# Two-block transformer stack: the order of ScalarE's and VectorE's work where layers of the second block meet, and at its gate

### What does this kernel compute?

```python
for i in range(DEPTH):                       # DEPTH = 2
    h = rms_norm_2(x, norm_g[i])
    proj = h @ w_in[i]                       # 1024 x 4096
    rq, rk, rv, rz, mq, mk, mv, mz = jnp.split(proj, cuts, axis=-1)
    ...                                      # retention and block attention, gated by rz and mz
    y = jnp.concatenate([r_out, m_out], axis=-1).astype(x.dtype) @ w_out[i]
    x = x + y
    gate = jax.nn.sigmoid((rms_norm_2(x) @ w_ple_gate[i]).astype(f32))
    e = rms_norm_2(p[i] @ w_ple[i], ple_norm_g[i]).astype(f32)
    x = x + (gate * e).astype(x.dtype)
```

### What does the change do?

Only the order of instructions on ScalarE and VectorE changes; no work is added or dropped, and TensorE's order stays. It applies in both layers of the second block, in two places.

At a layer's start VectorE adds quarter 1 ahead of weighing quarter 0, and makes the low part of weight chunk 1 ahead of weighing quarter 2 and adding quarter 3. ScalarE squares quarters 0 and 1 and makes the high part of chunk 1 ahead of the sigmoid of quarter 3 (second layer).

At the gate the sum of squares is finished one chunk earlier, and the root, its reciprocal and the normalising of the embedding are done behind the split of chunk `GATE_AT + 2`, not behind that of `GATE_AT + 3`.

```diff
--- before, ScalarE, a layer's start
                 if l:
                     gate_sigmoid(l - 1, 0)
                     gate_sigmoid(l - 1, 1)
-                    start2_to_high(l, 0)
+                start2_to_high(l, 0)
+                if l:
                     gate_sigmoid(l - 1, 2)
-                    start2_to_high(l, 1)
+                start2_to_high(l, 1)
+                start2_squared(l, 0)
+                start2_squared(l, 1)
+                split2_high(l, 1)
+                if l:
                     gate_sigmoid(l - 1, 3)
-                    split2_high(l, 1)
-                    start2_to_high(l, 2)
-                    start2_squared(l, 0)
-                    start2_squared(l, 1)
-                else:
-                    start2_to_high(l, 0)
-                    start2_to_high(l, 1)
-                    start2_squared(l, 0)
-                    start2_squared(l, 1)
-                    split2_high(l, 1)
-                    start2_to_high(l, 2)
+                start2_to_high(l, 2)
                 start2_to_high(l, 3)
--- ScalarE, the gate
                     if c == GATE_AT + 1:
                         gate_to_high(l, 3)
-                    if c == GATE_AT + 2:
                         act.wait_ge(ffn_h.sem, ffn_h.at(L + l, 4))
                         squared_quarter(2)
                         squared_quarter(3).then_inc(ffn_squared.sem, 1)
-                    if c == GATE_AT + 3:
+                    if c == GATE_AT + 2:
                         nc.scalar.activation(ple_ss, ple_ss, ACT.Sqrt, bias=eps2, scale=1.0 / D).then_inc(ple_root.sem, 1)
--- VectorE, a layer's start
                 start2_add(l, 0)
+                start2_add(l, 1)
                 dve.wait_ge(par_loaded, (l + L + 1) * 16)
                 chain.then(dve, tt(gains, par[:, C_NG:C_NG + KD], par[:, C_FG:C_FG + KD], ALU.mult))
                 start2_weigh(l, 0)
-                start2_add(l, 1)
                 start2_low(l, 0)
                 start2_weigh(l, 1)
                 start2_add(l, 2)
                 start2_low(l, 1)
+                split2_low(l, 1)
+                start2_weigh(l, 2)
                 start2_add(l, 3)
-                start2_weigh(l, 2)
-                split2_low(l, 1)
                 start2_low(l, 2)
--- VectorE, the gate
                     if c == GATE_AT + 1:
                         gate_low(l, 3)
-                    if c == GATE_AT + 2:
                         dve.wait_ge(ffn_squared.sem, ffn_squared.at(L + l, 1))
                         tt(ssum, squares4[:, 0:2], squares4[:, 2:4], ALU.add).then_inc(ffn_sum.sem, 1)
-                    if c == GATE_AT + 3:
+                    if c == GATE_AT + 2:
                         dve.wait_ge(ffn_root.sem, ffn_root.at(L + l, 1))
                         nc.vector.reciprocal(rinv_g, ssum).then_inc(ffn_rinv.sem, 1)
```

### Where does the old version spend its time?

One profiled execution on the slowest core, in us unless ns is written; L12 is line 12 of the kernel. 1 busy time (PEld: TensorE's weight loads), 2 busy tenths in 40 slices (PEclk: granted clock), 3 DMA queues, 4 the chain that ended last, 5 costly groups with the idle time before them and its releaser, 6 DMA issues.

```text
span 1604.4 us, 21086 instructions
## 1 busy us (share of the span) xinstructions
PE 1566.8 (98%) x8014; PEld 1321.3 (82%) x8014; DVE 1021.8 (64%) x1290; ACT 876.7 (55%) x1077; POOL 27.9 (2%) x20
## 2 busy tenths in 40 slices
PE   7999999999999999999999999999999999999998
PEld 6888888788778888888888878877888888888887
DVE  6968875556565553687886564566454575677575
ACT  5756666554454443576666645435444365566564
POOL 0000000000000000000000000000000000000000
PEclk9999999999999999999999999999999999999999
DMA  7434444444355555444344534445545564445432
GB/s 259 149 141 158 142 147 157 158 146 147 128 207 194 184 173 196 159 158 158 132 138 153 181 132 145 144 165 185 186 175 195 211 230 166 149 164 202 177 135 77
DMA packets 39161, 264.80 MB, mean 165 GB/s; under 512 B 4343, under 2 KB 5016, under 8 KB 8344
## 3 DMA queue, kind: packets, MB, share of 16 engines
q1 hardware_dynamic: 37816, 260.63, 45.9%
q10 hardware_dynamic: 1248, 2.83, 0.5%
HBM read 261.61 MB, written 1.84 MB: 164 GB/s over the span
## 4 chain that ended last, share of the span: by engine, by line
PE 83%; DVE 6%; issue 5%; ACT 5%; DMA 0%; ACTq 0%; DVEq 0%
PE ps L571 22%; PE ps L573 22%; PE ps L572 22%; PE ps L576 4%; ACT w_high L1099 3%; PE ps L849 2%; PE ps L851 2%; PE ps L850 2%; PE ps L703 2%; DVE scratch L1533 2%; DVE w_low L1533 1%; DVE conv L1620 1%; PE ps L737 1%; PE ps L676 0%; PE ps L678 0%
## 5 line engine op out<-in xcount | busy, mean ns | idle before, releaser
L1533 DVE TENSOR_TENSOR w_low<-w_raw,w_high 128x2048 fp32r<-128x2048 f32 (+1 forms) x248 | 559.4, 2257 | 481.3 <-ACT w_high L1099 406.3
L1099 ACT ACTIVATE w_high<-w_raw 128x2048 fp32r<-128x2048 f32 (+1 forms) x198 | 372.6, 1883 | 361.2 <-PE ps L573 348.4
L571 PE MATMUL ps<-w_high,u_high 128*128 128x512 f32 x1376 | 551.1, 401 | 2.2 <-DVE w_low L1533 2.2
L573 PE MATMUL ps<-w_high,u_low 128*128 128x512 f32 x1376 | 538.4, 391 | 0.0
L572 PE MATMUL ps<-w_low,u_high 128*128 128x512 f32 x1376 | 537.0, 390 | 0.0
L571 PEld LDWEIGHTS ps<-w_high,u_high 128*128 128x128 f32 x1376 | 259.4, 188 | 56.5 <-DVE w_low L1533 4.4
L573 PEld LDWEIGHTS ps<-w_high,u_low 128*128 128x128 f32 x1376 | 258.7, 188 | 55.4
L572 PEld LDWEIGHTS ps<-w_low,u_high 128*128 128x128 f32 x1376 | 259.5, 189 | 52.4 <-issue 1.9
L571 PE MATMUL ps<-w_high,b_high 128*128 128x512 f32 x384 | 152.4, 397 | 1.9 <-issue 1.9
L573 PE MATMUL ps<-w_high,b_low 128*128 128x512 f32 x384 | 149.9, 390 | 0.0
L572 PE MATMUL ps<-w_low,b_high 128*128 128x512 f32 x384 | 149.6, 390 | 0.0
(11 more groups left out here) (234 smaller groups left out, 1420.8 us busy)
## 6 DMA issues: line engine op xcount, KB each, us to landing
w_raw<-in_stream SPq DMA_DIRECT2D x240, 1024.0 KB, 4.8
w_raw<-in_stream SPq DMA_DIRECT2D x8, 512.0 KB, 3.3
h<-in_x SPq DMA_DIRECT2D x4, 256.0 KB, 5.8
ple_gain<-in_ple_g ACTq DMA_DIRECT2D x2, 512.0 KB, 5.5
out<-h SPq DMA_DIRECT2D x4, 256.0 KB, 2.0
par<-in_pars SPq DMA_DIRECT2D x3, 269.0 KB, 4.8
scratch<-in_const SPq DMA_DIRECT2D x1, 768.0 KB, 7.2
rev<-scratch ACTq DMA_DIRECT2D x1, 768.0 KB, 3.6
```

What stands on the lines that cost most here:

```text
L571: nc.tensor.matmul(o, hi, whi, start=start, stop=False, **kw)
L573: return nc.tensor.matmul(o, lo, whi, start=False, stop=stop, **kw)
L1099: nc.scalar.activation(WH[:, c % RING, 0:n], W[:, c % RING, 0:n], ACT.Copy).then_inc(high_ready, 1)
L1533: return nc.vector.tensor_tensor(out=o, in0=a, in1=b, op=op)
```

### How fast was the old version?

| what | before |
|---|---|
| time, median of 3 runs | 1606.43 us (1605.61 to 1607.82) |
| profiled execution: its own time / its span | 1606.43 us / 1604.4 us |
| TensorE (PE) busy | 1566.8 us, 98% of the span |
| VectorE (DVE) busy | 1021.8 us, 64% |
| ScalarE (ACT) busy | 876.7 us, 55% |
| share of the chain that ended last: PE / DVE / issue / ACT | 83% / 6% / 5% / 5% |
| mean granted TensorE clock | 0.998 |

### Did it help?

Slower: a run takes 1.0% more time than it did.

The changed kernel takes 1622.95 us (median of 4 runs, 1622.84 to 1623.05) against 1606.02 us (the kernel before, median of 4; the experiments compare with 15 runs of it, median 1606.31): a ratio of 1.0105, 95% interval 1.0093 to 1.0117. It is 16.9 us slower, beyond the predicted range.

A forecast was written before the change was run, and what follows sets the result against it. The prediction took TensorE to bound the second block: gate stalls 5.4 us plus layer-start stalls 2.3 and 3.3, less a 0.4 us wait, made 10.6 us more, giving 1617.0 us, range 1613.0 to 1620.5.

The forecast's parts named there:

- The direction: Whole kernel: predicted to get slower, by 0.66%; chances slower 0.93, same 0.05, faster 0.02.
- the four places: Second block, both layers: TensorE stalls at each gate (2.7 us each) and each layer's start (2.3 and 3.3 us).
- the sum: Second block: 5.4 + 2.3 + 3.3 - 0.4 = 10.6 us lost, as each stall stays.
- The way named as the strongest to end not slower: Gate and layers' starts: stalls vanish, only a 0.4 us wait goes, 1606.0 us; chance of same 0.05.
- the stall at the gate: Gate, both layers: last chunk's low part ends 2.95 us later, so TensorE waits 2.7 us, 5.4 us together.
- those at the layers' starts: Layers' starts: TensorE waits for quarter 3, added later, 2.3 us in the first layer and 3.3 us in the second.
- one wait of 0.4 us: Border of the two layers: TensorE's wait for `h`, which the change aims near, goes and wins back 0.4 us.
- one path: Gate: 2.48 us normalising, two reciprocals and two earlier squares delay the last low part by an estimated 2.95 us.
- the 0.25 us of slack: Gate, before the change: last chunk's low part ends at 1429.46 us, TensorE starts the pair of chunks at 1429.71.

### Why was the prediction wrong?

The direction, the four places and the length of the waits were right; the sum lacked the price of the lower clock that followed them. The way named as the strongest to end not slower, that TensorE needs neither the pair's second low part nor quarter 3 so early, did not come about: in the first layer it waited 2.69 us for the one and 2.15 us for the other.

**The main cause.** The new order makes TensorE, which bounds the second block, wait in four places, 10.8 us in all against 0.9 before. Behind each of the four waits the granted clock was at 0.50 for about 3.4 us. From the start of the second block to the end the changed kernel takes 17.0 us more: 9.9 us of waits, and 7.1 us that go with the lower clock (four stretches of 3.4 us at half speed lose 6.8 us).

**The waits, point by point.** The prediction put the stall at the gate at 2.7 us in each layer; 2.69 and 2.71 were measured. It put those at the layers' starts at 2.3 and 3.3 us; 2.15 and 3.25 were measured. It let one wait of 0.4 us go, at the border of the layers, and a second of 0.5 us went too. The 0.4 us wait went with the change at the gate and stayed, at 0.39 us, where only the layers' starts were reordered; the 0.5 us wait went with the layers' starts. The waits come to 9.9 us more, against 10.6 predicted.

**The step that failed** is the sum, which took each stall at its length alone and TensorE's rate as fixed; the slower matmuls behind the stalls stood in it at nothing, and they came to about 7 us. After a stall of 2.69 us the matmuls started 0.43 us apart in place of 0.23 for about eight of them. With the four waits filled by matmuls that nobody reads, the granted clock stayed at 1.00 in those places of the profile and the kernel took 1619.14 us in place of 1622.95, although VectorE and ScalarE finished no sooner. The price could have been read ahead: in the profile before, the first block has a wait of 2.20 us (for ScalarE, until 77.58 us) with this behind it:
```profile
77.58 1.06 PE L576 MATMUL ps<-con,conv 128*128 128x128 f32 x8 [2.20 <-ACT scratch L1217]
78.40 0.47 PE L571 MATMUL ps<-w_high,u_high 128*128 128x512 f32 x1
78.72 0.49 PE L572 MATMUL ps<-w_low,u_high 128*128 128x512 f32 x1
79.00 0.63 PE L573 MATMUL ps<-w_high,u_low 128*128 128x512 f32 x1
79.43 0.63 PE L571 MATMUL ps<-w_high,u_high 128*128 128x512 f32 x1
```
These are rows of PE's timeline; the last two start 0.43 us apart. A wait of 1.95 us, until 944.55 us, also has a granted clock of 0.50 behind it (946 to 948 us). So of the five waits of 1.95 to 2.20 us that this block has behind its first 20 us, two show the price. The line of the clock on the page of the profile, at 40 us to a slice, shows no dip there. The Trainium skill, page "TensorE: Matmul & The Clock Gate", section "What's actually happening", says that a gate sets the array's clock to 1.2 or 2.4 GHz by how busy the engine has been; the two levels agree with the 0.50 and 1.00 of this trace.

**What the prediction left out at the gate.** The prediction put the gate's wait down to one path: 2.48 us of normalising ahead of the last chunk's low part on VectorE, and two squares ahead of the third chunk's high part on ScalarE. The changed kernel's rows bear this path out: VectorE idles 1.46 us for that high part, in place of 0.30, and then runs without a gap through the normalising to the last low part. But a second path ends nearly as late. With the gate alone reordered and the normalising put back, TensorE still waited 1.44 us of the 2.69, and the kernel took 1609.61 us, so taking the normalising away saves only 1.25 us of the wait. The rest comes from ScalarE, whose table load (1.28 us) and root now stand ahead of the last high part. In the kernel before they stood behind it:
```profile
1425.23 1.91 ACT L1311 ACTIVATE w_high<-w_raw 128x2048 fp32r<-128x2048 f32 x1
1427.15 1.28 ACT L1488 ACT_TABLE_LOAD   x1
```
With the normalising put back, table load and root lie between the two high parts for 1.68 us (1426.54 to 1428.22); less the 0.25 us of slack that is 1.43 us, and 1.44 was measured. In the changed kernel the last high part was done 1.1 us after the normalising had started, so for these 1.1 us VectorE would have had to wait anyway. The Trainium skill, page "TensorE: Matmul & The Clock Gate", section "Architectural detail: the array is 16× 32×32, not 1× 128×128", says that ScalarE and VectorE take their queues strictly in order. The trace agrees: the last low part started 1.30 us after its high part was done, right behind the normalising.

**How far the cause is settled.** With the starts alone reordered the kernel took 1611.91 us, with the gate alone 1612.79. The long waits of the two, 10.4 us, add up to nearly the 10.8 us of the changed kernel; the slow stretches don't, since in each of the two profiles only one of two waits was followed by the lower clock, against four of four in the changed kernel. That idling brings the clock down at these places is shown by filling it, in one profile: four of four places held, where six of the eight unfilled waits of 2.15 to 3.25 us in the second block were followed by the lower clock. Why one wait of 2.7 us is followed by the lower clock and another isn't stays open.

### What carries over to other kernels?

When the bounding engine has almost no idle time, look at the work that was just in time before anything is moved ahead of it: here 0.25 us of slack met about 3 us of moved work. Follow a moved instruction on both engines of a producer chain, because the step that comes last may be held by the other one. For a wait of TensorE of about two microseconds or more, add to its length the slow matmuls that may follow, some 1.7 us in this kernel, and count that as a chance and not as certain. In the six profiles of this case, past the first 20 us, the lower clock came with 10 of the 30 waits of 1.80 to 2.20 us in the first block, with 6 of the 8 of 2.15 to 3.25 us in the second, and with none of 0.90 to 1.45 us.

### What was unexpected of the hardware?

The lower clock behind a wait is there in one execution and absent in the next. At the same instruction of the first block, a turn that waits for ScalarE, the kernel before idled 2.19 us (until 711.94 us of its span) and the clock held at 1.00; the changed kernel idled 2.18 us (until 710.90) and it fell, to 0.51 in the next two microseconds. Waits of 1.44 and 1.45 us at the gate left it at 1.00.

The clock also fell once with no idle time in front: at 1304 us with the waits filled, where the trace has TensorE busy throughout, from 1300.63 to 1303.41 us with eight matmuls of 33 rows by 384 columns. In the other profiles it held at the same place.
